# Holding GpSimd's squares between blocks, an early home for one weight unit, squares and stores moved

## What was changed

- GpSimd squares the Fourier rows and adds them up. Its pass for `j` now waits until the low weights of block 4 + `j` + 3 are there, and its sums `hTs` until those of block 11 are.
- Unit 11 of expert 0 is loaded into an SBUF range of its own (`spare`), once the last row tile is stored, and no longer into a slot of `raw` after the sample products of chunk 0. It is split in its turn with the other units, and unit 12 is now the first that waits for a slot.
- The transposes of the identity: 34 in place of 58 at the start; in expert 0, 14 ahead of unit 7, 20 ahead of unit 8 and 20 ahead of unit 12, in place of 30 ahead of unit 11.
- The gather for expert 1 waits until ScalarE has split unit 12 of expert 0.
- In the last expert ScalarE squares the first three row tiles after units 8, 10 and 12, and no longer one after the other at the second stop. The roots stay there.
- The stores of the output count on other semaphores, and the last but one scatter to the output waits only for those of the first eight tiles.

```diff
+SQUARES = {8: 0, 10: 1, 12: 2}
+STORE = (0, 1, 2, 0, 1, 2, 0, 0, 3, 3)
+IDLE = {7: 14, 8: 20, RAW + 1: 20}
...
+        spare = at("spare", 64 * KB, [P, UNIT])
...
+        def unit_at(e, i):
+            return spare[:, :] if isinstance(e, int) and e == 0 and i == RAW else raw[:, slot_of(i), :]
...
-            for i in range(RAW, UNITS):
+            sp.wait_ge(acc_out[1], 16 * (TILES // 2 + 1))
+            load_unit(0, RAW)
+            for i in range(RAW + 1, UNITS):
                 sp.wait_ge(pe_s, released(i - RAW))
                 load_unit(0, i)
...
             for j in range(1, JH):
+                pool.wait_ge(winl_ok, JH + 4 + j)
                 pool.tensor_tensor(sqf[:, :], yfour[:, j, :], yfour[:, j, :], ALU.mult).then_inc(qfs_ok, 1)
...
             pool.wait_ge(abl_ok, JH)
+            pool.wait_ge(winl_ok, 2 * JH + 4)
...
             pool.wait_ge(routed, 2)
+            pool.wait_ge(sh_ok, RAW + 2)
             gather(1, 1)
...
-            for s in range(4):
-                pool.wait_ge(f_out[s], 16 * sum(min(h, 3) == s for h in HOME))
+            for s in range(3):
+                pool.wait_ge(f_out[s], 16 * STORE.count(s))
             pool.wait_ge(z_ok, 1)
             pool.indirect_dma_start(out, bass.IndirectOffsetOnAxis(sidx[:, 0:1], 0), accP[:, :], None).then_inc(z_out, 16)
+            pool.wait_ge(f_out[3], 16 * STORE.count(3))
             pool.wait_ge(z_ok, 2)
...
+                    if last and i in SQUARES:
+                        row_squares(SQUARES[i])
...
                         if last:
                             for t in ROWS_STOP.get(b, ()):
-                                row_squares(t)
-                            for t in ROWS_STOP.get(b, ()):
                                 row_root(t)
                         if first and b == 0:
-                            split_hi(e, RAW)
                             split_hi(e, RAW + 1)
...
                         if first and b == 0:
-                            split_lo(e, RAW)
                             split_lo(e, RAW + 1)
...
-            idle_turns(58)
+            idle_turns(34)
...
-                    if i == RAW and not later:
-                        idle_turns(30, 7)
+                    if not later and i in IDLE:
+                        idle_turns(IDLE[i], 6 if i < RAW else 7)
                     pe.wait_ge(sl_ok, e * UNITS + (i + 1))
```

More of the change, by code:

```diff
@@ L474, in load_unit @@
                     ks = slice(r * kn, (r + 1) * kn)
-                    dst = raw[:, slot_of(i), :].rearrange("p (k f) -> p k f", k=kn)
+                    dst = unit_at(e, i).rearrange("p (k f) -> p k f", k=kn)
                     sp.dma_start(dst[:, :, 0:w], up_v[e, :, ks, fs]).then_inc(raw_in[slot_of(i)], 16)
@@ L547, in _ @@
             for s in range(4):
-                sp.wait_ge(f_out[s], 16 * sum(min(h, 3) == s for h in HOME))
+                sp.wait_ge(f_out[s], 16 * STORE.count(s))
             sp.wait_ge(z_out, 32)
@@ L705, in store_rows @@
                 pool.wait_ge(fo_ok, t + 1)
-                pool.dma_start(out_t[t], fx[t][:, :]).then_inc(f_out[min(HOME[t], 3)], 16)
+                pool.dma_start(out_t[t], fx[t][:, :]).then_inc(f_out[STORE[t]], 16)
             pool.wait_ge(added[0], (E - 1) * 16)
@@ L998, in split_hi @@
                     act.wait_ge(pe_unit, e * UNITS + (i - SPL + 1))
-                act.activation(spl_h[:, i % SPL, :], raw[:, slot_of(i), :], ACT.Copy).then_inc(sh_ok, 1)
+                act.activation(spl_h[:, i % SPL, :], unit_at(e, i), ACT.Copy).then_inc(sh_ok, 1)
             def gathered_hi(n, first=0):
@@ L1067, in expert @@
                     n = i + SPL
-                    if first and RAW <= n <= ends[0] + SPL:
+                    if first and RAW + 1 <= n <= ends[0] + SPL:
                         pass
@@ L1423, in split_lo @@
                 dve.wait_ge(sh_ok, e * UNITS + (i + 1))
-                dve.tensor_tensor(spl_l[:, (i + 2) % SPL, :], raw[:, slot_of(i), :], spl_h[:, i % SPL, :].bitcast(F32),
+                dve.tensor_tensor(spl_l[:, (i + 2) % SPL, :], unit_at(e, i), spl_h[:, i % SPL, :].bitcast(F32),
                                   ALU.subtract).then_inc(sl_ok, 1)
@@ L1849, in sample_in @@
                     i = first_unit(c) + k // kn
-                    u = raw[:, slot_of(i), (k % kn) * 2 * w:(k % kn + 1) * 2 * w]
+                    u = unit_at(e, i)[:, (k % kn) * 2 * w:(k % kn + 1) * 2 * w]
                     for q in range(QS):
```

## The computation

```python
def encoder_trunk(x, ...):
    h = rmsnorm(x, norm_mix[l])
    u = jnp.einsum("bsd,de->bse", h, w_in[l])
    u_b, u_c, u_x, u_f = jnp.split(u, [D_CONV, 2 * D_CONV, 3 * D_CONV], axis=-1)
    y_conv = rmsnorm(short_conv_mixer(u_b, u_c, u_x, conv_w[l]), g_conv[l])
    y_four = rmsnorm(fourier_mixer(u_f), g_fourier[l])
    y_mix = jnp.concatenate([y_conv, y_four], axis=-1)
    x = x + jnp.einsum("bse,ed->bsd", y_mix, w_out[l])
    x = x + expert_choice_moe(rmsnorm(x, norm_ffn[l]), w_router[l], w_gate[l], w_up[l], w_down[l])
    return rmsnorm(x, norm_final)
```

## Where the time went without the edit

| what | value |
|---|---|
| median of the runs | 2470.16 us |
| the profiled execution's own time | 2468.36 us |
| its span | 2466.5 us |
| TensorE (PE) busy | 2431.5 us, 99% |
| VectorE (DVE) busy | 1617.3 us, 66% |
| ScalarE (ACT) busy | 1371.5 us, 56% |
| GpSimd (POOL) busy | 240.9 us, 10% |
| PE busy from 150 to 200 us | 42.27 of 50 us, GpSimd 22.76 us |
| PE busy from 460 to 500 us | 32.38 of 40 us |
| granted TensorE clock, 493 to 495 us | 0.50 |
| granted TensorE clock, mean of the run | 0.995 |

### Profiler output for the unedited kernel

One profiled execution on the slowest core, in us unless ns is written; L12 is line 12 of the kernel. 1 busy time (PEld: TensorE's weight loads), 2 busy tenths in 40 slices (PEclk: granted clock), 3 DMA queues, 4 the chain that ended last, 5 costly groups with the idle time before them and its releaser, 6 DMA issues.

```text
span 2466.5 us, 45246 instructions
## 1 busy us (share of the span) xinstructions
PE 2431.5 (99%) x18322; PEld 1901.4 (77%) x18322; DVE 1617.3 (66%) x1337; ACT 1371.5 (56%) x1293; POOL 240.9 (10%) x261
## 2 busy tenths in 40 slices
PE   9989999899999999999999999999999999999998
PEld 8878888677777777777777777777777777777775
DVE  5454468666766676766676666666767676757676
ACT  6323443555655565555555555656555565656565
POOL 0030234001010101010101010101010101010102
PEclk9999999999999999999999999999999999999999
DMA  6012436578686878687868686878787878787887
GB/s 208 24 35 69 138 129 197 218 281 312 256 314 263 314 263 315 263 314 262 316 259 316 261 316 257 317 258 319 259 319 258 319 259 319 263 315 270 307 329 278
DMA packets 308447, 634.43 MB, mean 257 GB/s; under 512 B 21552, under 2 KB 85168, under 8 KB 308016
## 3 DMA queue, kind: packets, MB, share of 16 engines
q1 hardware_dynamic: 296640, 594.16, 65.6%
q0 software_dynamic: 11632, 37.51, 5.0%
HBM read 605.39 MB, written 26.21 MB: 256 GB/s over the span
## 4 chain that ended last, share of the span: by engine, by line
PE 86%; DMA 3%; DVE 2%; ACT 1%; SPq 1%; issue 1%; POOLq 0%; POOL 0%; ACTq 0%; DVEq 0%
PE ps L414 20%; PE ps L415 19%; PE ps L416 19%; PE ps L1857 12%; PE ps L1865 6%; PE ps L1568 4%; DMA raw<-in_w_gate_dram 2%; PE ps L1760 2%; PE ps L1875 2%; DVE spl_l L1424 1%; ACT spl_h L999 1%; PE ps L1801 1%; SPq L476 0%; PE ps L1884 0%; SPq L477 0%
## 5 line engine op out<-in xcount | busy, mean ns | idle before, releaser
L1424 DVE TENSOR_TENSOR spl_l<-raw,spl_h 128x2048 fp32r<-128x2048 f32 x528 | 1209.2, 2292 | 548.4 <-ACT spl_h L999 547.7
L999 ACT ACTIVATE spl_h<-raw 128x2048 fp32r<-128x2048 f32 x528 | 1011.4, 1917 | 567.2 <-PE ps L416 405.6
L414 PE MATMUL ps<-spl_h,xT 128*128 128x512 f32 x1408 | 557.7, 396 | 11.2 <-DVE spl_l L1424 11.1
L415 PE MATMUL ps<-spl_l,xT 128*128 128x512 f32 x1408 | 550.6, 391 | 0.0
L416 PE MATMUL ps<-spl_h,xT 128*128 128x512 f32 x1408 | 550.0, 391 | 0.0
L414 PEld LDWEIGHTS ps<-spl_h,xT 128*128 128x128 f32 x1408 | 265.3, 188 | 89.6 <-issue 19.8
L1857 PE MATMUL ps<-raw,xTs 128*32 128x256 f32 (+1 forms) x6144 | 314.2, 362 | 0.6 <-ACT xTs L1008 0.6
L416 PEld LDWEIGHTS ps<-spl_h,xT 128*128 128x128 f32 x1408 | 265.2, 188 | 56.8
L415 PEld LDWEIGHTS ps<-spl_l,xT 128*128 128x128 f32 x1408 | 265.6, 189 | 53.0
L414 PE MATMUL ps<-spl_h,g 128*128 128x512 f32 x704 | 278.3, 395 | 0.3 <-DVE spl_l L1424 0.3
L1857 PEld LDWEIGHTS ps<-raw,xTs 128*32 128x32 f32 x6144 | 189.4, 110 | 110.3 <-issue 7.9
(11 more groups left out here) (270 smaller groups left out, 2130.5 us busy)
## 6 DMA issues: line engine op xcount, KB each, us to landing
raw<-in_w_up_dram SPq DMA_DIRECT2D x352, 512.0 KB, 9.4
raw<-in_w_gate_dram SPq DMA_DIRECT2D x352, 512.0 KB, 11.1
raw<-in_w_down_dram SPq DMA_DIRECT2D x176, 1024.0 KB, 13.7
win_raw<-in_w_in_dram SPq DMA_DIRECT2D x16, 512.0 KB, 3.9
piece<-in_w_in_dram SPq DMA_DIRECT2D x12, 512.0 KB, 4.3
xt<-in_x_dram SPq DMA_DIRECT2D x10, 512.0 KB, 8.7
xr<-in_x_dram SPq DMA_DIRECT2D x10, 512.0 KB, 4.0
acc_dram<-xr SPq DMA_DIRECT2D x10, 512.0 KB, 2.6
```

The costliest lines, as they stand in the source:

```text
L414: eng.matmul(o, a_h, b_h, start=first, stop=False, skip_group_check=True)
L415: eng.matmul(o, a_h, b_l, start=False, stop=False, skip_group_check=True)
L999: act.activation(spl_h[:, i % SPL, :], raw[:, slot_of(i), :], ACT.Copy).then_inc(sh_ok, 1)
L1424: dve.tensor_tensor(spl_l[:, (i + 2) % SPL, :], raw[:, slot_of(i), :], spl_h[:, i % SPL, :].bitcast(F32), ALU.subtract).then_inc(sl_ok, 1)
```

## Measured

Faster: a run takes 0.76% less time than it did.

| | kernel before | kernel after |
|---|---|---|
| median of the runs | 2469.84 us | 2449.68 us |
| profiled execution, own time | 2468.36 us | 2448.24 us |
| its span | 2466.5 us | 2446.3 us |
| PE busy | 2431.5 us | 2424.5 us |
| DVE busy | 1617.3 us | 1603.5 us |

The ratio is 0.9924, with a 95% interval of 0.9907 to 0.9941: 20.2 us less. Timed once more on another occasion, together with its experiments, the same kernel took 2451.09 us against 2465.45 us, a ratio of 0.9938 (0.9922 to 0.9955). So the change is worth 14 to 20 us; the kernel before was itself some 4 us quicker on the later occasions. One of the four runs of the kernel before took 4106.08 us and has no part in the ratio; the other three took 2466.79 to 2470.16 us.

The account below looks back on a forecast made before the run. TensorE is busy 99% of the span, so only its gaps and half-clock stretches can be won: 9.1 + 1.5 + 1.3 + 4.7 + 3.5 = 20 us, most reaching the end, giving 2451 us, range 2446 to 2460 us.

Parts of the forecast that it names:

- The hold of GpSimd's squares: Projection: passes held behind VectorE's low-weight groups remove TensorE's 7.73 us wait and about 1.4 us of slow clock, 9.1 us.
- a shared rate: Rival for the projection: GpSimd and VectorE only share a rate by bytes moved, so halved instructions leave the 7.7 us wait.
- The strongest way to the other side: Held passes, some 5 us each, delay VectorE's convolution work in three blocks TensorE waits for; ends near 2472 us.
- The start: With 34 transposes, not 58, turning x begins about 3 us earlier, of which ScalarE's weights leave about 1.5 us.
- Expert 0: Filling the gap ahead of unit 8 saves about 1.3 us; unit 11 early lets unit 12 start sooner, about 4.7 us.
- The last expert: Moving three squares off ScalarE's stop removes TensorE's 2.75 us wait and the slow running behind it, about 3.5 us.
- The stores counted apart: End of the run: the stores' changed counts are worth nothing, since the last sum and its scatter end the run.

## Afterwards

### Why the prediction was right

The prediction was 2451 us, from a sum of 20 us; 2449.68 us was measured, 20.2 us less, and 14.4 us less on a later occasion. The direction, the range and the main cause held. The main cause of the gain is the hold of GpSimd's squares, 11.35 us less by itself. Several smaller terms did not hold, and that their sum came out so close was partly luck.

**The hold of GpSimd's squares: right, and the main cause of the gain.** The prediction read a slow group of VectorE's low weights as GpSimd holding VectorE up, and gave 9.1 us. With the hold alone the kernel took 2454.76 us against 2466.11 us, 11.35 us less, and the trace was 9.63 us shorter in that stretch: 7.73 us of TensorE waiting, and most of the rest the half clock behind it (granted clock 0.50 from 178 to 180 us in the trace of before, 1.00 with the hold). That it is an exclusion for whole instructions, and not a shared rate, is shown by the run in which GpSimd's instructions were cut into halves and nothing was held: the eight low-weight instructions took 10.3 us in place of about 16, TensorE waited 2.05 us, and the kernel gained 6.0 us. The Trainium skill, "SBUF — State Buffer", section "Who interferes with whom", says that a VectorE instruction with two SBUF inputs contends with a GpSimd instruction that reads SBUF, and that the ports which the two share are an exclusive lock. The trace agrees: the low weights read both `win_raw` and `win_h` in SBUF, and one that takes 0.34 us alone took 3.10 us beside a GpSimd addition of 2.94 us.

**The strongest way to the other side, that the held passes block the convolution work in later blocks: it happened but cost TensorE nothing.** One pass ran beside two convolution instructions, which took 4.54 us in place of 2.60 us. VectorE's wait for TensorE behind them shrank from 3.69 to 1.75 us, so 1.75 us of slack were left.

**The start, forecast at 1.5 us: about 0.8 us.** The transposes of the identity at the start were cut from 58 to 34. In the four traces with 34 TensorE came to the first Fourier block 1.84, 1.90, 1.79 and 0.46 us earlier than in that of before, mean 1.5 us (the 0.46 us is of a trace with a granted clock of 0.51 from 12.5 to 16.0 us). But three kernels whose start was untouched also came 0.6 to 1.2 us earlier: their 58 transposes did not take the 9.07 us of the trace of before (7.87 us in one). Against the mean of the four traces with 58 (0.7 us) some 0.8 us are left. The forecast rested on one slow execution.

**Expert 0, forecast at 1.3 + 4.7 us: about 4 us.** Forecast were 1.3 us for filling the gap ahead of unit 8, so that the clock stays up, and 4.7 us for having unit 11 there early. The kernel with this part alone took 2462.0 us against 2466.11 us, 4.1 us less, with an interval of 1.7 to 6.4 us. In its trace TensorE came 5.5 us earlier across unit 11's old place and kept 4.5 us of it behind unit 12, near the 4.7 us. Two steps were mis-sized. Filling the gap ahead of unit 8 did save 1.43 us of slow clock up to the list transposes (the shift grew from 11.35 to 12.78 us), but 1.03 us came back at once: TensorE now reached those transposes at 460.33 us, while VectorE was busy until 461.7 us with the three low splits ahead of the lists, so that the gather of the sample rows went out late and TensorE waited 1.11 us for it, in place of 0.07. The slow clock had hidden that VectorE was the next limit. And the comparison with the trace of before overstated the rest: two traces without this part were 1.55 and 2.4 us shorter over the same stretch, mostly because their granted clock was 1.00 behind the wait for unit 11, where it was 0.50 in that of before, which cost 1.6 us.

**The last expert, forecast at 3.5 us: nothing. This step failed.** The forecast was that the squares of three output row tiles leave the point at which TensorE ends a chunk and its slots come free (the stop), so that a wait of 2.75 us and the slow clock behind it go. The squares did leave the stop and the wait went. But the rows were then also normed and stored earlier: 1.5 MB of stores went out at 2360.8 to 2363.6 us, 3.0 us behind the first of the weight loads that the same stop lets go (2357.83 us), where before they went out 9.4 us behind it. Two units then came 4.76 us apart in place of 2.7, and TensorE waited 0.57 and 1.75 us. With the stores held back until unit 20 was done, those waits went and this expert was 3.3 us shorter in its trace than before in place of 0.4: near the forecast, had nothing collided. The total didn't show it (2448.57 us). With the squares put back the kernel took 2451.32 us, and the change beside it 2451.09 us. Some 1.6 us of the forecast were also no sure gain: behind the squares' wait of 2.6 to 2.9 us the granted clock was 0.50 in three traces but 1.00 in two, of which one has the squares put back. The Trainium skill, "DMA: Bandwidth & Descriptors", section "Queues, rings and completion order", says that a DMA engine takes turns between the queues that have work. The traces fit that: stores on GpSimd's queue delayed loads on SyncE's, of which the first had been issued 3.0 us ahead of them.

**The stores counted apart: nothing, as forecast.** The time from TensorE's last matmul to the end was 8.75 us after and 9.73 us before, but 8.46 to 8.96 us in three other kernels with the old counts.

The terms come to 0.8 + 10.1 + 4 + 0 = 15 us, the first two from several traces each, the 4 from the timing of that part alone. (The stretch with GpSimd's squares is 9.56 us shorter than before's in the mean of five traces with the hold, and 0.5 us longer in that of the two traces without it, before's own at 0 among them.) That lies nearer the repeated measurement, 14.4 us, than the first, 20.2 us. That the forecast of 20 us met the first measurement so closely was partly luck: both rest on slower executions of the kernel before, and this made up for the last expert's term, which gave nothing.

### What to carry to other kernels

Look at the longest duration of a short instruction, not its mean: one that takes 0.34 us alone and as long as a GpSimd instruction beside one is being shut out, and either holding GpSimd's pass back or cutting it shorter helps. When a wait is removed from an engine, ask what it starts earlier and which queue that shares: squares moved off ScalarE's critical stop made stores go out into a burst of loads. And size small terms against the spread of several traces of unchanged stretches, since one trace was off by 1 us at its start and 1.5 to 2.4 us in expert 0. What a slow clock costs behind a wait of 2 to 3 us isn't the same in every execution.

### What the hardware showed that was not expected

- VectorE's short instructions got through between GpSimd's back-to-back ones, about one for each: eight of 0.34 us took some 16 us beside six instructions of 2.3 to 2.9 us, six of the eight ending just behind one of them (2.35 to 3.10 us), and 10.3 us beside halves of 1.3 to 1.6 us. In these two traces the cost was about one GpSimd instruction for each short one that met it.
- GpSimd is held up the other way too: beside convolution instructions of 1.3 us, its squaring took 3.23 us in place of 2.32 and its addition 3.82 us in place of 2.95. A copy of one column that takes it 0.18 us took 2.22 us in expert 0, beside one split of VectorE of 2.29 us, and ended 0.04 us behind it.
- The same 58 transposes at the start took 9.07 us in one execution and 7.87 us in another, so that work meant only to pass time can itself set the start.
- The slow clock behind a wait differs from run to run. Behind the same wait of 7.73 us TensorE worked 3.2 us at half clock in the trace of before (granted clock 0.50 from 178.48 to 181.7 us), and 5.6 us in that of the kernel with expert 0's part alone (177.41 to 183.0 us). Behind waits of 2.62 and 2.68 us in the last expert it was 1.00, behind 2.75, 2.82 and 2.88 us in three other traces 0.50; but behind the wait for unit 11 in expert 0 it was 0.50 after 2.54 us in one trace and 1.00 after 2.64 us in another, so the length of the wait doesn't decide it alone.
